# Layer 1's input projections as one stage of seven-product block pairs, and its retention cores as a pipeline over heads

### Which function is being tuned?

```python
def odd_layer(x, c, ret_s0, pos, ada_w, ada_b, norm_g, w_in, ret_g, w_out):
    b, length = x.shape[:2]
    h, gate = ada_norm(x, c, ada_w, ada_b, norm_g)
    q, k, v, g = split_cols(h @ w_in, ODD_SPLITS)
    q = rotary(q.reshape(b, length, H_C, DK_C), pos)
    k = rotary(k.reshape(b, length, H_C, DK_C), pos) * DK_C ** -0.5
    v = v.reshape(b, length, H_C, DV_C).astype(jnp.float32)
    ...
    step = lambda s, qc, kc, vc: retention_step(s, qc, kc, vc, log_gamma)
    o, s_new = run_chunks(step, s0, (q, k, v), pick_chunk(length, RET_CHUNK))
    o = rms_norm(o, ret_g).astype(x.dtype).reshape(b, length, W_C) * jax.nn.silu(g)
    return x + gate * (o @ w_out), s_new.astype(state_dtype)

def retention_step(s, q, k, v, log_gamma):
    ...
    a = jnp.einsum('bqhd,bshd->bhqs', q, k) * decay
    o = jnp.einsum('bhqs,bshe->bqhe', a, v) + inner * jnp.einsum('bqhd,bhde->bqhe', q, s)
    ...
    s_new = jnp.exp(c * log_gamma)[None, :, None, None] * s + jnp.einsum('bshd,bshe->bhde', k_dec, v)
    return s_new, o
```

### What does the change do?

All 96 block products of layer 1's input projection come first. They are taken in 48 pairs; pairs 0 and 1 stay as they were. From pair 2 on a pair (256 output rows, 2048 inner, 544 columns) is a 2 x 2 block product by Strassen's scheme in its form with shared sums: seven products of 8 tiles x 272 columns x 3 matmuls, 168 matmuls in the place of 192. Four block sums of activations are made once and split; four block sums of weights are made for every pair on VectorE, and the seven weight blocks are split in halves of 1024 columns. VectorE also adds the parts of the result that PSUM can't accumulate. Rotary and SiLU are applied to the finished pair, and it is stored to DRAM. Then the eight retention cores run one after the other with nothing of the projection between them: q, k, v and g are loaded back head by head in two sets of buffers, eight state buffers are stored and loaded in turn, and the next head's transposes and scores stand among the last state updates of the head before. The first two tiles of the output product are worked in among the last head's last pieces.

```diff
+PAIRS = ((C_VC, 512, 0, 4), (C_VC, 512, 256, 6), (C_QC, 256, 0, 0), (C_KC, 256, 0, 2), (C_GC, 512, 0, 8), (C_GC, 512, 256, 10))
+NP = len(PAIRS) * HC
...
+UNIT_SLOT = (0, 1, 2, 3, 0, 1, 2)
+UNIT_MADE = (1, 2, 3, 4, 6, 5, 7)
...
+        w_src = (w_raw(0, 0), s2, w_raw(0, 1), w_raw(1, 0), s1, w_raw(1, 1), s2)
...
-            with sp.Fori(0, HC) as h:
-                src = [ds(h * 256 + (c + 128 * e), 128) for c in (C_QC, C_KC) for e in range(2)] + \
-                    [ds(h * 512 + (c + 128 * e), 128) for c in (C_VC, C_GC) for e in range(4)]
-                for j in range(12):
-                    load(h * 12 + (N_C + j), (N_C + j) % 2, wio[:, :, src[j]])
-            out_product(N_WA, woo[:, 0:KT, :])
+
+            for p in range(NP):
+                c0, per, off, _ = PAIRS[p % 6]
+                for i in range(2):
+                    if p == 0:
+                        sp.wait_ge(s["lo"], N_W0 + KT - 1 + i)
+                    elif p == 1:
+                        sp.wait_ge(s["p_lo"], i + 1)
+                    elif p == 2:
+                        sp.wait_ge(s["p_lo"], 5 + i)
+                    else:
+                        sp.wait_ge(s["p_lo"], made(p - 1) + 3 + 2 * i)
+                    at = c0 + per * (p // 6) + off + 128 * i
+                    sp.dma_start(slot[1 - i], wio[:, :, at:at + 128]).then_inc(p_raw[i], 16)
...
+            def head_in(h, what, at, dst, sm):
+
+                for n in range(3):
+                    sp.wait_ge(p_st[n], B_st[n] + 32 * (h + 1))
+                sp.dma_start(dst, proj_d[h, at:at + 4].rearrange("k p t -> p k t")).then_inc(sm, 16)
...
+            def pair_out(p):
+                pool.dma_start(proj_d[p // 6, PAIRS[p % 6][3]:PAIRS[p % 6][3] + 2].rearrange("k p t -> p k t"),
+                               DST[p % 3]).then_inc(p_st[p % 3], 16)
...
-            def head_transfers(h, first, last):
...
-
-                for b in range(4):
-                    store_state(h, b)
-                for b in range(4):
-                    wait_for(sst[b], h * 32 + 16)
...
+            for h in range(HC):
+                for b in range(NB):
+                    pool.wait_ge(s["c_upv"], B["c_upv"] + 16 * h + 2 * b + 2)
+                    pool.dma_start(O[9][0][b, h].rearrange("(k p) e -> p k e", p=128), SB[b]).then_inc(sst[b], 16)
+                    if h < HC - 1 and b >= 1:
+                        pool.wait_ge(sst[b - 1], 16 * h + 16)
+                        load_state(h + 1, b - 1)
+                if h < HC - 1:
+                    pool.wait_ge(sst[NB - 1], 16 * h + 16)
+                    load_state(h + 1, NB - 1)
...
+            def pair_hi(p, pos):
+                if p == 2 and pos < 4:
+                    act.wait_ge(*((s["p_free"], 3), (s["p_done01"], B["p_done01"] + 7), (s["p_free"], 4), (s["p_done01"], B["p_done01"] + 8))[pos])
+                else:
+                    act.wait_ge(s["p_free"], freed(p) + (-2, -1, 0, -3, 1, 2, 3)[pos])
+                if pos in (0, 2, 5):
+                    act.wait_ge(p_raw[pos // 5], 16 * (p + 1))
+                else:
+                    act.wait_ge(s["p_sum"], 4 * (p - 2) + {4: 1, 1: 2, 3: 3, 6: 4}[pos])
+                A(w_hi(pos), w_src[pos], ACT.Copy).then_inc(s["p_hi"], 1)
...
+            for p in range(2, NP):
+                pair_hi(p, 2)
+                pair_hi(p, 3)
+                act.wait_ge(s["p_free"], freed(p) + 1)
+                if p == 2:
+                    act.wait_ge(s["t_lo"], B["t_lo"] + 4)
+                else:
+                    act.wait_ge(p_st[p % 3], B_st[p % 3] + 16 * stores_before(p))
+                A(DST[p % 3][:, 1, 0:HALF], PJ[:, 0, 0:HALF], ACT.Copy).then_inc(s["p_r"], 1)
+                if p > 2 and is_gate(p - 1):
+                    pair_silu(p - 1)
+                pair_hi(p, 5)
+                pair_hi(p, 4)
+                act.wait_ge(s["p_free"], freed(p) + 3)
+                A(DST[p % 3][:, 0, 0:HALF], PJ[:, 0, 0:HALF], ACT.Copy).then_inc(s["p_c11"], 1)
+                pair_hi(p, 6)
+                if p + 1 < NP:
+                    pair_hi(p + 1, 0)
+                    pair_hi(p + 1, 1)
+            pair_silu(NP - 1)
...
+            def sum1(p):
...
+                TT(s1, w_raw(1, 0), w_raw(1, 1), ALU.add).then_inc(s["p_sum"], 1)
...
+            def sum2(p):
...
+                TT(s2, s1, w_raw(0, 0), ALU.add).then_inc(s["p_sum"], 1)
...
+            def sum3(p):
+                TT(w_raw(1, 0), w_raw(1, 0), w_raw(0, 0), ALU.add).then_inc(s["p_sum"], 1)
...
+            def sum4(p):
...
+                TT(s2, s2, w_raw(0, 1), ALU.add).then_inc(s["p_sum"], 1)
...
+            def pair_lo(p, pos):
+                dve.wait_ge(s["p_hi"], made(p) + UNIT_MADE[pos])
+                TT(w_lo(pos), w_src[pos], w_hi(pos).bitcast(F32), ALU.subtract).then_inc(s["p_lo"], 1)
...
+            t1 = link(TT(A11, A11, A12, ALU.subtract))
+            dve.sem_inc(s["t_sum"], 1)
+            TT(A12, A12, A22, ALU.subtract).then_inc(s["t_sum"], 1)
+            dve.wait_ge(s["t_sum"], B["t_sum"] + 2)
+            link(TT(A22, A22, A11, ALU.add))
...
+            for p in range(2, NP):
+                d0, d1 = DST[p % 3][:, 0], DST[p % 3][:, 1]
+                e0 = 5 * (p - 2)
+                rot = p > 2 and is_rotary(p - 1)
+                sum4(p)
+                pair_lo(p, 2)
+                pair_lo(p, 3)
+                if rot:
+                    rotate1(p - 1)
+                dve.wait_ge(s["p_r"], p - 1)
+                dve.wait_ge(s["p_free"], freed(p) + 2)
+                TT(d0[:, HALF:T], bank_b, d1[:, 0:HALF], ALU.subtract).then_inc(s["p_ev"], 1)
+                pair_lo(p, 5)
+                pair_lo(p, 4)
+                if rot:
+                    rotate2(p - 1)
+                dve.wait_ge(s["p_free"], freed(p) + 4)
+                TT(d1[:, HALF:T], bank_b, d1[:, 0:HALF], ALU.subtract).then_inc(s["p_ev"], 1)
+                pair_lo(p, 6)
+                dve.wait_ge(s["p_free"], freed(p) + 5)
+                dve.wait_ge(s["p_ev"], e0 + 2)
+                TT(d1[:, HALF:T], d1[:, HALF:T], bank_c, ALU.subtract).then_inc(s["p_ev"], 1)
+                if p + 1 < NP:
+                    sum1(p + 1)
+                    pair_lo(p + 1, 0)
+                dve.wait_ge(s["p_free"], freed(p) + 6)
+                TT(d1[:, 0:HALF], bank_b, d1[:, 0:HALF], ALU.subtract).then_inc(s["p_ev"], 1)
+                if p + 1 < NP:
+                    sum2(p + 1)
+                    sum3(p + 1)
+                dve.wait_ge(s["p_free"], freed(p) + 7)
+                dve.wait_ge(s["p_ev"], e0 + 1)
+                TT(d0[:, HALF:T], bank_c, d0[:, HALF:T], ALU.subtract).then_inc(s["p_ev"], 1)
+                if p + 1 < NP:
+                    pair_lo(p + 1, 1)
...
+            def state_updated(h, b):
+                for kk in range(2):
+                    bank = X[:, 2 + kk, :] if h == HC - 1 and b >= 4 else PJ[:, kk, :]
+                    dve.wait_ge(s["c_up"], B["c_up"] + 16 * h + 2 * b + kk + 1)
+                    STT(SB[b][:, kk], SB[b][:, kk], RTt[h % 2][:, T + NS + NB + 4:T + NS + NB + 5], bank,
+                        ALU.mult, ALU.add).then_inc(s["c_upv"], 1)
...
+            values_copied(0)
+            for n in range(3):
+                dve.wait_ge(p_st[n], B_st[n] + 16 * (NP // 3))
+            for h in range(HC):
+                final = h == HC - 1
+                scores_masked(h)
+                queries_padded(h)
+                if h > 0:
+                    head_sums(h - 1)
+                    state_updated(h - 1, 7)
+                stacks_low(h)
+                key_mask(h, 0)
+                if final:
+                    split_lo(N_WA, N_WA % 2)
+                for b in range(4):
+                    state_updated(h, b)
+                    key_mask(h, b + 1)
+                    if h > 0:
+                        gate(h - 1, b)
...
+                state_updated(h, 4)
+                key_mask(h, 5)
+                if final:
+                    dve.wait_ge(s["c_o"], B["c_o"] + 4 * HC)
+                    split_lo(N_WA + 1, (N_WA + 1) % 2)
+                    head_sums(h)
+                else:
+                    values_copied(h + 1)
+                state_updated(h, 5)
+                key_mask(h, 6)
+                if final:
+                    for k in range(4, 8):
+                        mixed_lo(1, k)
+                state_updated(h, 6)
+                key_mask(h, 7)
+            state_updated(HC - 1, 7)
...
+            unit_act = ((AH[:, 0:8, 0:HALF], AL[:, 0:8, 0:HALF]), (TH[:, 2], TLb[:, 1]), (AH[:, 8:16, 0:HALF], AL[:, 8:16, 0:HALF]),
+                        (TH[:, 1], TLb[:, 0]), (TH[:, 0], TLa[:, 0]), (AH[:, 0:8, HALF:T], AL[:, 0:8, HALF:T]),
+                        (AH[:, 8:16, HALF:T], AL[:, 8:16, HALF:T]))
...
+            unit_bank = (PJ[:, 0], PJ[:, 1], PJ[:, 0], PJ[:, 1], AD, PJ[:, 1], AD)
+
+            for p in range(2, NP):
+                for pos in range(7):
```

(269 more changed lines are left out.)

818 lines of the change are left out of this document (496 added, 322 removed).

### What does the profiler show before the change?

How to read it: one execution, slowest core, us unless ns; L and a number is a source line. 1 busy time by engine, 2 the same in 40 slices (tenths; PEclk the granted TensorE clock), 3 DMA queues, 4 the chain that set the end, 5 groups by cost and what they waited for, 6 DMA issues and landing times.

```text
span 2953.6 us, 52648 instructions
## 1 busy us (share of the span) xinstructions
PE 2834.2 (96%) x22294; PEld 2634.3 (89%) x22294; DVE 1093.6 (37%) x1568; ACT 878.7 (30%) x1265; POOL 238.5 (8%) x381
## 2 busy tenths in 40 slices
PE   4789999999999989999999999999999999999998
PEld 3679998888999989899998989989899898899998
DVE  4334542323334353233342423334234342533422
ACT  3255553323332232232222222223232132311321
POOL 1020000000001000010100101010010101110111
PEclk8899999999999999999999999999999999999999
DMA  9974535666654433352533525344252533664442
GB/s 322 316 229 122 155 87 160 202 188 204 206 164 134 138 95 112 126 158 76 179 101 121 162 79 176 101 136 148 79 183 79 169 115 114 192 214 130 129 129 67
DMA packets 525812, 442.84 MB, mean 150 GB/s; under 512 B 12255, under 2 KB 492021, under 8 KB 525056
## 3 DMA queue, kind: packets, MB, share of 16 engines
q1 hardware_dynamic: 485664, 300.30, 35.4%
q0 software_dynamic: 39808, 139.43, 13.4%
q10 hardware_dynamic: 144, 0.07, 0.0%
HBM read 370.36 MB, written 72.51 MB: 150 GB/s over the span
## 4 chain that ended last, share of the span: by engine, by line
PE 92%; DMA 4%; ACT 1%; DVE 1%; issue 1%; POOL 0%; ACTq 0%; SPq 0%; DVEq 0%; POOLq 0%
PE PJ L1608 74%; DMA W_raw<-in_ada_w_even 3%; PE X L2094 2%; PE X L1590 2%; PE AD L1627 2%; PE X L2088 2%; PE X L2061 1%; PE X L2031 1%; PE X L2022 1%; PE PJ L1973 1%; PE X L1620 1%; PE X L1627 1%; DMA work<-in_x_prompt 0%; PE AD L1635 0%; PE X L1744 0%
## 5 line engine op out<-in xcount | busy, mean ns | idle before, releaser
L1608 PE MATMUL PJ<-act_hi,W_hi 128*128 128x272 f32 x5760 | 1680.4, 292 | 4.4 <-DVE W_lo L1066 3.9
L1608 PE MATMUL PJ<-act_hi,W_lo 128*128 128x272 f32 x5760 | 1661.1, 288 | 0.0
L1608 PE MATMUL PJ<-act_lo,W_hi 128*128 128x272 f32 x5760 | 1660.8, 288 | 0.0
L1608 PEld LDWEIGHTS PJ<-act_hi,W_hi 128*128 128x128 f32 x5760 | 1087.2, 189 | 42.4 <-issue 33.2
L1608 PEld LDWEIGHTS PJ<-act_lo,W_hi 128*128 128x128 f32 x5760 | 1087.1, 189 | 3.3
L1608 PEld LDWEIGHTS PJ<-act_hi,W_lo 128*128 128x128 f32 x5760 | 1084.9, 188 | 0.0
L1066 DVE TENSOR_TENSOR W_lo<-W_raw,W_hi 128x2048 fp32r<-128x2048 f32 x185 | 423.8, 2291 | 628.2 <-ACT W_hi L628 627.1
L628 ACT ACTIVATE W_hi<-W_raw 128x2048 fp32r<-128x2048 f32 x185 | 353.0, 1908 | 280.7 <-PE PJ L1608 249.1
L632 ACT ACTIVATE tiles<-PJ 128x272 f32<-128x272 f32 (+1 forms) x222 | 88.1, 397 | 1036.4 <-PE PJ L1608 1031.8
L1506 DVE SCALAR_TENSOR_TENSOR W_raw<-W_raw,work,X 128x512 f32<-128x512 f32 x128 | 90.0, 744 | 148.4 <-PE X L2031 148.4
L1627 PE MATMUL AD<-W_raw,cs 128*32 128x256 f32 x1280 | 85.6, 412 | 29.7 <-DMA W_raw<-in_ada_w_even 25.3
(11 more groups left out here) (365 smaller groups left out, 2235.3 us busy)
## 6 DMA issues: line engine op xcount, KB each, us to landing
W_raw<-in_w_in_odd SPq DMA_DIRECT2D x96, 1024.0 KB, 5.9
W_raw<-in_ada_w_even SPq DMA_DIRECT2D x24, 2048.0 KB, 9.9
W_raw<-in_ada_w_odd SPq DMA_DIRECT2D x24, 2048.0 KB, 8.4
W_raw<-in_w_in_even SPq DMA_DIRECT2D x40, 1024.0 KB, 11.3
W_raw<-in_state_ret POOLq DMA_DIRECT2D x64, 512.0 KB, 6.7
out<-W_raw POOLq DMA_DIRECT2D x64, 512.0 KB, 3.2
W_raw<-in_w_out_odd SPq DMA_DIRECT2D x32, 1024.0 KB, 5.9
W_raw<-in_w_out_even SPq DMA_DIRECT2D x16, 1024.0 KB, 5.8
```

The lines of the kernel that those rows point to most:

```text
L1608: last = mm(PJ[:, c, 0:HALF], w[:, par, k], x[:, k, c * HALF:(c + 1) * HALF], start=(k == 0 and a == 0), stop=(k == KT - 1 and a == 2))
```

### What were the times without the change?

| what | value |
| --- | --- |
| median of 3 runs | 2951.18 us (2948.01 to 2951.21) |
| span of the profiled execution, which is its time | 2953.6 us, mean granted TensorE clock 0.981 |
| TensorE busy | 2834.2 us (96%) |
| VectorE busy | 1093.6 us (37%) |
| ScalarE busy | 878.7 us (30%) |
| mean DMA rate | 150 GB/s |
| chain of waits | 92% TensorE, 74% of the span block products |
| one head of layer 1 (1349.78 to 1529.46 us) | TensorE busy 179.09 of 179.68 us, VectorE 64.54, DMA engines 41%, 128 GB/s |

### What was predicted before the run?

The prediction took layer 1 as bound by TensorE: 2951 - 138 (units) + 13 (waits and start) + 62 (cores) + 7 (fill) - 15 (bubble) = 2880 us. It said 2885 us, range 2840 to 2945.

### Faster or slower?

The kernel now needs 3.8% less time.

The kernel after takes 2838.6 us (median of 4 runs, 2836.4 to 2841.2), the kernel before beside it 2949.6 us: a ratio of 0.962, interval 0.961 to 0.963, 111 us less.

A forecast was written before the change was run, and what follows sets the result against it.

The forecast's parts named there:

- 138 us for the units: Layer 1's input products: Strassen removes 24 matmuls, 3.01 us, from 46 of 48 pairs, 138 us less if products stay dense.
- VectorE keeps pace: Block pairs: block sums, splits, evacuations and rotation take 19 of a pair's 21.1 us on VectorE; 5 us of waits added.
- The start: Start of layer 1: the longer norm and the activations' block sums cost 8 us more.
- A core of 43 us, 62 us given back: Retention cores without products as cover: 43 us a head expected, so 8 x 7.8 = 62 us are given back.
- The strongest way to a slower kernel: Retention cores: state transfers and projection reloads saturate the DMA engines, a head takes 55 us, about 2976 us; slower 0.10.
- Fill and bubble: Around the cores: 7 us lost filling the pipeline, some 15 us gained from the bubble before the output product.

### Why was the prediction right in its way and wrong in its size?

The main cause of the 111 us: TensorE bounds the input products, and Strassen's scheme takes one unit of eight, 24 matmuls or 3.01 us, out of 46 pairs. A pair went from 24.08 to 21.13 us, 136 us in all. With plain products of eight units in the same new order the kernel took 2979.0 us, 26 us more than the kernel before, of which about 10 come from that version's own order of work on VectorE; with the seven units it takes 2838.6. The order alone brings nothing, the left-out units bring everything. The prediction had this: it said 138 us for the units, and the pairs stayed dense as it assumed (TensorE busy 950.70 of 950.70 us over 45 of them).

**VectorE keeps pace: right.** VectorE, with block sums and splits to make, was said to need 19 of a pair's 21.1 us at most, and to cost 5 us of waits. It was busy 739 of 972 us in the stage, and the only wait of TensorE for it there is 0.4 us. The start was said to cost 8 us more; the first two pairs and the turn to the scheme took some 4.5 us over their matmuls (pair 3 begins at 1160.7 us; a pair of 21.1 us and 48.2 us of work before it leave 4.6 of the 73.9 us since the first product). So 13 us were forecast and 4.5 measured.

**A core of 43 us, 62 us given back: the step that failed.** For a head's retention core without products over it, the prediction had TensorE's 35 us, 37 us for 13.7 MB of transfers at 371 GB/s and 29 us of VectorE, and then took 43 us for their combination, since VectorE and TensorE wait for each other at every state update (the interlock). Measured are 37.0 us a head, so 8 x 1.8 = 14 us are given back, not 62. The transfers' term was right by itself: the five heads from the third on moved 13.7 MB each at 362 GB/s and took 37.8 us. The 6 us put on top of it were wrong. The limits don't add up, the highest one counts: with half of the state stores left out a head is 35.64 us; with updates of 64 columns in place of 512 on VectorE the undelayed head is 34.15 us, but the average stays at 37.2; and with both every head after the first is 34.15 us, with TensorE busy all the time. That is, the interlock costs TensorE 1.5 us, and this time passes while the transfers run that hold a head at 37 us anyway. The core was never hidden on TensorE before (35.2 us a head between the products, on the critical path), so moving it out could cost only what the next limits stand above TensorE's time.

**The strongest way to a slower kernel: its mechanism was right, its size wrong.** It said that the state buffers' transfers and the reloads of q, k, v and g saturate the DMA engines, and that a head then takes 55 us. Transfers do bound the cores: the DMA engines are busy throughout in the late heads at 365 and 368 GB/s, and with every state stored twice the late heads took 47.8 us and the kernel 2906.8 us. But 13.7 MB at 55 us would be 249 GB/s, and from the second head on the transfers ran at 319 to 368 GB/s, so no head came near 55 us. The Trainium skill, "DMA: Bandwidth & Descriptors", section "Where 436 GB/s comes from", puts the limit between HBM and the on-chip memory at about 358 GB/s for a core. The trace is near it and somewhat above: 367 GB/s over 311 us with the states stored twice; here the measurement decides.

**Fill and bubble: wrong in sign, small.** 7 us were to be lost at the start of the cores and 15 us gained before the output product, 8 us less in sum. Measured, the kernel before had 491.2 us beside the input products: 281.6 of cores, 192.8 of sixteen output tiles, and 17 us of bubble. After it are 510.6 us: 12.6 us from the last unit to the first scores, in which TensorE waits 6.5 us for the first head's values (a load that took 15.2 us, issued while the first states were loading), 259.0 us for seven heads, 70.5 us for the last head with the two first output tiles, and 168.5 us for the other fourteen. With eight heads of 37.0 us and sixteen tiles taken off, 22 us are left where there were 17: 5 us more, not 8 less.

Together: -136 (units) + 4.5 (start) + 14 (heads) + 5 (fill and bubble) = -112 us. The trace has 111.8 us less from layer 1's first product to the end of the output product's sixteenth tile, and the kernel's time fell by 111 us. The forecast's terms were -138 + 13 + 62 - 8 = -71, and it was set 5 us above their sum, at 66 us less.

What stays open: whether the 345 to 368 GB/s of the cores' stage are set by the DMA engines or by the memory behind them. No run tells these apart.

### What carries over to other kernels?

Here TensorE was dense and VectorE was not, and a scheme that trades products for sums paid its full share, since the sums and the added splits of one block pair fit in the products' time on VectorE (76% busy); price that fit first. When work is moved out from between products, price each limit of the bare stage by itself (TensorE's own time, bytes over the measured rate, the interlock) and take the highest; add to it only what the chain can show to be serial. This stage, whose limits lie within some ten per cent of each other, gained little from relieving one: half of the stores left out brought 10 us, short updates nothing, both reliefs 23.

### What did the hardware show that wasn't expected?

Mixed traffic, states in and out beside loads of activations, kept all 16 DMA engines busy at 365 and 368 GB/s through whole heads of 36 us, and moved 367 GB/s over 311 us when bytes were added. TensorE lost by waiting twice over: with the states stored twice it stood idle for 53 of 311 us in the heads, and its mean granted clock there was 0.91 of the 2.4 GHz level. With half of the stores left out and short updates, where it didn't wait at all, the clock was 1.00, and nearly the same instructions (1126 against 1112) took 239 us of busy time instead of 258. And an update on VectorE has a large fixed part: 0.28 us for 64 columns and 0.743 us for 512, which makes 1.03 ns a column and some 0.21 us besides.
